# Every fourth row of V summed on VectorE in all token blocks

### Which function is being tuned?

```python
xs = (xf.reshape(nb, 128, D), eidx.reshape(nb, 128, kk), g.reshape(nb, 128, kk))   # kk = 8 heads * 16 = 128

def block(args):
    xb, ib, gb = args
    a = jax.nn.gelu(jnp.einsum('td,tkd->tk', xb, expert_u[ib]), approximate=False)
    return jnp.einsum('tk,tkd->td', a * gb, expert_v[ib])
...
y = peer(x1, ...)
e = sigmoid(x1 @ ple_wg[i] + ple_bg[i]) * (p[i] @ ple_wp[i])
x = layer_norm(DN_ALPHA * x1 + y + e, ln2_g[i], ln2_b[i])
```

### Which lines change?

VectorE takes every fourth row of V in all groups from the third to the last but one of a layer, so in all four blocks. The first of a block's rows writes `yv`, the others add to it, and each block's end adds `yv` to `acc`. The last group is as before. TensorE skips these rows, and ScalarE makes no diagonals for them. In all, 92 rows of each layer move from TensorE to VectorE.

```diff
-VFIRST, VLAST = 2 * TOPK, PH * TOPK
+VFIRST, VLAST = 2 * TOPK, (NB * PH - 1) * TOPK
...
-                    elif i == VFIRST + VD - 1:
+                    elif i == VFIRST + VD - 1 or (i >= PH * TOPK and i % (PH * TOPK) == VD - 1):
                         e.tensor_scalar(yv[:, :], vrow[i % VR], w, None, ALU.mult).then_inc(v_added, 1)
...
                     ins.then_inc(y_added, 1)
                     e.drain()
-                    if b == 0:
-                        e.tensor_tensor(acc[:, b, :], acc[:, b, :], yv[:, :], ALU.add)
-                        e.drain()
+                    e.tensor_tensor(acc[:, b, :], acc[:, b, :], yv[:, :], ALU.add)
+                    e.drain()
...
-... stop=(h == PH - 1 and k == (TOPK - 2 if b in (0, NB - 1) else TOPK - 1)))
+... stop=(h == PH - 1 and k == TOPK - 2))
```

More of the change, by code:

```diff
@@ L1609, in _ @@
                         for m in range(2):
-                            ins = e.matmul(bank[m][:, :], diag[:, k, :], vrow[i % VR][:, m * 512:(m + 1) * 512], start=(h == 0 and k == 0), stop=(h == PH - 1 and k == (TOPK - 2 if b in (0, NB - 1) else TOPK - 1)))
+                            ins = e.matmul(bank[m][:, :], diag[:, k, :], vrow[i % VR][:, m * 512:(m + 1) * 512], start=(h == 0 and k == 0), stop=(h == PH - 1 and k == TOPK - 2))
                         ins.then_inc(v_free, 1)
```

### What does the profiler show before the change?

How to read it: one execution, slowest core, us unless ns; L and a number is a source line. 1 busy time by engine, 2 the same in 40 slices (tenths; PEclk the granted TensorE clock), 3 DMA queues, 4 the chain that set the end, 5 groups by cost and what they waited for, 6 DMA issues and landing times.

```text
span 3781.1 us, 25835 instructions
## 1 busy us (share of the span) xinstructions
PE 3004.2 (79%) x7696; PEld 1341.3 (35%) x7696; DVE 2120.8 (56%) x4948; ACT 676.8 (18%) x1658; POOL 1984.4 (52%) x2100
## 2 busy tenths in 40 slices
PE   8999777778778888777699987777777788887776
PEld 4555433333223323222245544333322233333222
DVE  1447665575555655665424476665656555656654
ACT  1331111111111112111013211111111111121110
POOL 0014455566665666666500145555566666666665
PEclk9999888889999999999999998888899999999999
DMA  4127899998999999999831278998899999989998
GB/s 153 67 70 256 313 342 344 346 350 338 399 368 351 355 384 355 348 371 367 336 129 67 70 269 316 353 347 339 335 363 407 363 352 363 385 329 362 371 370 321
DMA packets 360799, 1174.41 MB, mean 311 GB/s; under 512 B 36946, under 2 KB 75986, under 8 KB 360404
## 3 DMA queue, kind: packets, MB, share of 16 engines
q0 software_dynamic: 294912, 1073.87, 74.7%
q1 hardware_dynamic: 63284, 98.59, 7.6%
q10 hardware_dynamic: 2464, 0.31, 0.1%
HBM read 1170.54 MB, written 2.10 MB: 310 GB/s over the span
## 4 chain that ended last, share of the span: by engine, by line
PE 27%; DVE 18%; POOL 16%; issue 15%; another core or an unknown queue 11%; DMA 9%; ACT 4%; DVEq 1%; ACTq 0%; SPq 0%; POOLq 0%
DVE arena L1066 10%; POOL arena L567 9%; PE bank L1610 8%; POOL arena L558 8%; DMA arena<-in_peer_v,rows 5%; PE bank L1389 5%; DMA arena<-in_peer_u,rows 4%; PE yv L1389 3%; ACT arena L795 3%; PE bank L1416 2%; PE yv L1547 1%; PE bank L1437 1%; PE yv L1467 1%; PE bank L1547 1%
## 5 line engine op out<-in xcount | busy, mean ns | idle before, releaser
L1610 PE MATMUL bank<-arena 128*128 128x512 f32 x3840 | 1906.7, 637 | 523.0 <-DMA arena<-in_peer_v,rows 318.4
L1066 DVE CUSTOM_DVE_ANT_0 arena<-arena,xps 128x1024 f32<-128x1024 f32 x1024 | 1237.4, 1214 | 629.3 <-DMA arena<-in_peer_u,rows 464.2
L567 POOL DMA_INDIRECT arena<-in_peer_v,rows x1024 | 974.6, 952 | 714.1 <-issue 281.8
L1610 PEld LDWEIGHTS bank<-arena 128*128 128x128 f32 x3840 | 719.3, 200 | 1696.4 <-issue 938.4
L558 POOL DMA_INDIRECT arena<-in_peer_u,rows x1024 | 972.5, 950 | 552.1 <-issue 293.0
L607 ACT ACTIVATE arena<-arena 128x16 f32<-128x16 f32 x64 | 13.9, 218 | 1897.9 <-issue 1160.9
L795 ACT ACTIVATE arena<-keep,arena 128x128 f32<-128x128 f32 x960 | 294.2, 388 | 299.1 <-remote 147.8
L1416 PE MATMUL bank<-xT,arena 128*128 128x128 f32 (+1 forms) x1024 | 250.2, 399 | 57.4 <-issue 55.5
L1416 PEld LDWEIGHTS bank<-xT,arena 128*128 128x128 f32 x1024 | 165.3, 203 | 132.5 <-issue 72.3
L1389 PE MATMUL bank<-arena,xT 128*128 128x512 f32 (+1 forms) x448 | 187.1, 573 | 6.4 <-DMA arena<-in_w_in 4.3
L1389 PE MATMUL yv<-arena,xT 128*128 128x512 f32 (+1 forms) x320 | 132.6, 569 | 0.0
(11 more groups left out here) (288 smaller groups left out, 1966.1 us busy)
## 6 DMA issues: line engine op xcount, KB each, us to landing
arena<-in_peer_wq SPq DMA_DIRECT2D x32, 1024.0 KB
arena<-in_w_in SPq DMA_DIRECT2D x12, 2048.0 KB, 8.0
arena<-in_peer_u,rows POOLq DMA_INDIRECT x1024
arena<-in_peer_v,rows POOLq DMA_INDIRECT x1024
arena<-in_w_out SPq DMA_DIRECT2D x4, 2048.0 KB, 8.2
arena<-in_ple_wg SPq DMA_DIRECT2D x4, 2048.0 KB
arena<-in_mixer SPq DMA_DIRECT2D x2, 2112.0 KB, 19.4
ln<-in_ln SPq DMA_DIRECT2D x8, 512.0 KB, 7.9
```

Source lines behind the costliest of these rows:

```text
L567: e.indirect_dma_start(vrow[i % VR], None, a["peer_v"], bass.IndirectOffsetOnAxis(ap=rows[:, n % RR, k:k + 1], axis=0)).then_inc(v_in[i % ...
L1066: e.tensor_tensor_reduce(r, r, xps[:, :], 1.0, 0.0, ALU.mult, ALU.add, dots[:, n % 2, k:k + 1]).then_inc(u_free, 1)
L1610: ins = e.matmul(bank[m][:, :], diag[:, k, :], vrow[i % VR][:, m * 512:(m + 1) * 512], start=(h == 0 and k == 0), stop=(h == PH - 1 and k ...
```

### How long did it take before?

| | before |
|---|---|
| median of 3 runs | 3772.61 us (3751.59 to 3772.97) |
| the profiled execution | 3782.9 us, span 3781.1 us |
| TensorE busy (matmul) | 3004.2 us, 79% |
| VectorE busy | 2120.8 us, 56% |
| GpSimd busy | 1984.4 us, 52% |
| ScalarE busy | 676.8 us, 18% |
| gather queue, share of 16 DMA engines | 74.7% |
| read from HBM | 1170.54 MB |

### What was expected?

It took gathers to bound undisturbed parts and TensorE those where it has other work. Query blocks at 10 us a layer and embedding steps at 8 us, some 36, less 2 for block-end sums, gave about 3738 us, 3690 to 3800.

### Did it help?

The edit cost 1.1% of the run time.

The changed kernel took 3802.45 us (median of 3 runs, 3793.3 to 3827.78) against 3772.61 us: a ratio of 1.0106, 95% interval 1.007 to 1.0142. Measured again, in 6 runs of it and 17 of the kernel before, the ratio was 1.0057 (1.0037 to 1.0078). So it is slower, by something from 0.4 to 1.4%, and the second measurement puts it at 0.6%.

What follows compares the result with a forecast made beforehand.

Steps and rivals of the forecast that it cites:

- undisturbed stretches: Stretches fed by gathers, where TensorE waits 0.58 us for the next row of V: moving rows shortens nothing there.
- 1.98 us off TensorE for each moved row: Across the 184 moved rows: TensorE loses about 364 us of work, 8 us of each group of 16 rows.
- a gain of 1 us for each embedding piece: At the eight embedding steps, where TensorE binds: 1 us saved at each, 8 us counted.
- 10 us a layer from the query blocks: Left-over query blocks at the start of block 1, where TensorE binds: about 10 us saved in each layer.
- the way to the other side: 1 us more in each of some 46 groups, about 3818 us; slower by over 1% was given 0.14.
- TensorE's half: Slower case: TensorE's longer gaps lower its granted clock; with VectorE's rows, 1 us more in each of some 46 groups.
- VectorE's half: Slower case: extra rows between dot products free U's slots later after stalls; with TensorE's clock, 1 us in each group.

### Why was the prediction wrong?

The main cause: where TensorE has both rows of V and a piece of the embedding step (one of eight pieces in a layer, for whose result VectorE waits), taking every fourth row off it made the piece's result come later, not sooner. From the gather of the last row of V ahead of a piece to VectorE's product of the piece took 26.0 us before and 27.1 us after (means of 16 pieces; 27.0 in another execution). While VectorE stands it frees no slot of U, and GpSimd, which issues U and V in turn, stops: its wait for VectorE from 1155 to 1600 us went from 30.6 us to 79.3 us, and to 65.3 us in the other execution. The gathers in the stretches with the pieces, both layers together, took 861.1 us before and 873.7 and 877.7 us after.

Three runs show that the loss comes from the work that TensorE lost, and in these groups. With TensorE relieved and VectorE's adds cut to one column, the loss was all there (ratio 1.0055, 1.0032 to 1.0077, where the whole change had 1.0057 in its second measurement). With VectorE's adds cut in the same way and TensorE given the missing work back as products with a zero matrix, it was gone (1.0003, 0.9981 to 1.0024). These two kernels differ only in what TensorE does for nothing (it waits for each of these rows to land, and multiplies), and the one with more work is faster; each ratio is to the kernel before on the same chip. And with the rows split everywhere but in the groups with embedding pieces the ratio was 1.0017 (0.9997 to 1.0038), with them split there and in the first block 1.0077 (1.005 to 1.0105).

What carries the loss inside TensorE is most likely its granted clock; that is argued and not shown. In the 6 us ahead of a piece the clock was 1.00 before, 0.78 to 0.84 in the means of the four profiles in which the work was missing there, and 0.97 to 1.00 in the others. But no run changed the clock by itself, and piece by piece it is a poor guide: five pieces of the changed kernel had 1.00 in these 6 us, and three of them took 20.7 to 21.3 us from their first record to the sigmoid, as long as the ones at about 0.7. Over the 24 us ahead of a piece the mean was 0.96 before and 0.78 after. The mean over the whole execution doesn't follow the time at all: 0.893 with the rows split outside these groups only, at a ratio of 1.0017, and 0.919 with them split there, at 1.0077. A rival is left: the zero products also put back TensorE's wait for the fourth row, and with it the moment at which a piece starts, which the change had moved 2.5 us ahead. No run took these two apart.

Point by point:

- The prediction said that in undisturbed stretches the gathers set the pace, so that moving rows shortens nothing there. Right: from 1000 to 1050 us they moved 402 GB/s before and 409 after.
- It took 1.98 us off TensorE for each moved row, 364 us in all, 8 us in each group of 16. This step failed first: it took the cost of a row as fixed. The busy time in the rows of V fell by 243 us (1906.7 to 1663.7), since a record of the rows that stayed went from 637 to 687 ns. Ahead of the piece at 1195 us, TensorE waited 3.12 us at the row that VectorE had, and the next three rows kept it busy for 7.11 us; three rows at 1.98 us are 5.94 us, so 1.2 us of the 2 us saved on the fourth was handed back.
- It counted a gain of 1 us for each embedding piece, because TensorE would be less behind when one came. The sign was wrong. TensorE is indeed less behind, so that a piece starts 2.5 us sooner after the gather of the last row ahead of it (6.4 us in place of 8.9); but from its first record to VectorE's product it took 20.8 us in place of 17.2 (20.7 in the other execution), so the product came 1.1 us later (0.9 in the other). The prediction had looked at how much work stands ahead of a piece, and not at how fast TensorE gets through it. 16 times 1.1 us is 18 us, and the second measurement lost 21 us (3805.09 against 3783.85). The two don't agree so well in every kernel: with the rows split in the embedding groups and the first block only, the product came 0.4 us later in the mean, and the gathers took 18.5 us longer over the stretches of the pieces. In the second execution of the changed kernel TensorE was not always what came last: ScalarE, which makes diagonals before it takes the sigmoid, went on to the sigmoid with no wait in between in 7 of the 16 pieces.
- It counted 10 us a layer from the query blocks at the start of block 1. The slice from 850 to 900 us did speed up, from 305 to 359 GB/s, and the next fell from 379 to 357. By the reciprocal at each group's end (L1088), group 8 was shorter by 3.3 and 2.7 us in the two layers, and group 9 longer by 4.7 and 3.5 us. With the split kept out of the embedding groups, which leaves this part in, no gain over the kernel before showed.
- It named as the way to the other side both VectorE's rows between the dot products and a lower clock from TensorE's longer gaps, at 1 us in each of 46 groups, and gave it 14%. TensorE's half was where the loss came from, but its place was the eight pieces of a layer and not all groups. VectorE's half is not clear of noise: with TensorE's work given back, its adds made the ratio 1.0029 (1.0003 to 1.0055) against 1.0003 (0.9981 to 1.0024) without them, and the intervals overlap. With TensorE relieved they add nothing that shows, 1.0057 against 1.0055: from 1155 to 1600 us VectorE stood 122.1 us in front of the pieces without them and 116.9 and 49.8 us in two executions with them, so it had time for them there.
- The clue was in the profile before. The first block, where the rows were already split, had a granted clock of 0.80 to 0.83, against 0.86 to 1.00 where they were not. The prediction quoted it and priced it as a side risk.

The Trainium skill, on the page TensorE: Matmul & The Clock Gate, section HAM oscillation — how this bites in real kernels, tells of a kernel whose waits for transfers let TensorE's clock fall to half, so that each burst of matmuls begins cold. The trace agrees: after the change the lower level, 0.50, was granted from 1220 to 1230 us, around an idle time of TensorE of 8.7 us, and in the 6 us ahead of the pieces the mean lay between 0.68 and 0.83 for 10 of the 16.

### What carries over to other kernels?

TensorE's speed here depended on how busy it was, and it didn't give back all the work that was taken off it: 243 of 364 us. Before moving work away from TensorE, look at the granted clock where such a split is already in place, and at what TensorE must deliver next to an engine that waits: price the piece behind the gap at the lower clock. And an engine that shows no idle time in front of its main work can still have slack: VectorE's waits lay in front of another instruction, and its extra adds cost nothing that showed. And where a change moves the start of a step, measure how late its result is from a point that the change leaves alone: from the first record of a piece to its product the delay was 3.5 us, of which 2.5 us was the earlier start.

### What did the runs show of the hardware?

Filling TensorE's gaps with products of a zero matrix, 720 records in the whole run, brought the mean granted clock of the execution from 0.875 to 0.931 with VectorE's adds in place, and from 0.875 to 0.934 without them, and the time of the latter from 3801.21 to 3781.86 us (the kernel before took 3782.71 and 3783.85 us beside them). So products whose stationary matrix is all zeros count as activity for the clock here.

The records of a piece on TensorE spanned about 10 us in every kernel (1195.19 to 1205.18 us in the one after), with a mean granted clock of 0.96 or more over the 16 us from its first record, but ScalarE could begin its sigmoid only 15.9 us after the first record before and 20.0 us after the change. The ends of matmuls are modelled in the profile; where another engine waits for TensorE, the waiting engine's record is the one to go by.
